# Widened queries pair by pair of heads, in a hybrid convolution and stick-breaking layer on eight cores

### Which function is being tuned?

```python
proj = jnp.einsum('bsd,de->bse', h_res, w_in[layer])
b_c, c_c, h_c, z_c, q, k, v, z_a = jnp.split(proj, 8, axis=-1)
conv_out = jax.nn.silu(z_c) * _short_conv(b_c, c_c, h_c, conv_w[layer])
attn_out = jax.nn.silu(z_a) * _stick_breaking_attention(q, k, v)
mix = jnp.concatenate([conv_out, attn_out], axis=-1)
sub = jnp.einsum('bse,ed->bsd', mix, w_out[layer])
h_res = _layer_norm(DEEPNORM_ALPHA * h_res + sub, ln_gain[layer], ln_bias[layer])

# in _stick_breaking_attention, for each block of 128 queries
z = jnp.einsum('bhqd,bhkd->bhqk', qb, kb)
neg_log_keep = jnp.where(strict, jax.nn.softplus(z), 0.0)
after = lax.cumsum(neg_log_keep, axis=3, reverse=True) - neg_log_keep
log_w = jax.nn.log_sigmoid(z) - after
w = jnp.where(strict, jnp.exp(log_w), 0.0)
outs.append(jnp.einsum('bhqk,bhkd->bhqd', w, vb))
```

### Which lines change?

The widened queries are made one pair of heads at a time, over all eight chunks of the model width. Pairs 0 and 1 are made in the eighth unit, ahead of its pieces 3 and 4, and pairs 2 and 3 in the ninth unit, ahead of pieces 3 and 4. Each pair waits only for its own two transposes, by a semaphore of its own. Their high and low parts lie by pair, and the scores read them with other strides. In steps 0 and 1 VectorE makes the low part of the next step's softplus ahead of the minimum and clamp of the step after it. ScalarE's queue issues two of the first loads and no longer three, and in two places one piece of fill moves to the neighbouring half step.

```diff
-HALF_PIECES = [..., 6, 7, 4, 4, 16, 7, 10, 3, 16, 7, 6, 6, ...]
+HALF_PIECES = [..., 6, 6, 5, 4, 16, 7, 10, 3, 16, 6, 7, 6, ...]
...
-KQ_PIECES = (0, 3)
+KQ_PLACES = [(NPRE - 2, 3), (NPRE - 2, 4), (NPRE - 1, 3), (NPRE - 1, 4)]
...
-        kq_hi = k_all[:, NKT - 1, :, :, :].rearrange("p i a t -> p (i a) t")
-        kq_lo = [t[:, :, BANK:WIDE] for t in (sp_hi, sp_lo, wt_hi, wt_lo)]
+        kq_hi = k_all[:, NKT - 1, :, :, :].rearrange("p i a t -> p (i a t)").rearrange("p (a r t) -> p a r t", a=PAIRS, r=2)
+        kq_lo = parts[:, :, :, BANK:WIDE]
...
-        ACT_LOADS = [LOAD["w", G_V, chunk, 0] for chunk in range(2 * HP - 1)]
+        ACT_LOADS = [LOAD["w", G_V, chunk, 0] for chunk in range(HP)]
...
-                        .then_inc(keys_turned, 16)
+                        .then_inc(keys_turned[pair], 16)
...
-            def absorbed_queries(j):
-
-                if j == 0:
-                    for u in [UNITS.index(("q", i)) for i in range(2)]:
-                        pe.wait_ge(proj_free[bank(u)], taken(u))
-                    pe.wait_ge(keys_turned, 16 * 2 * PAIRS)
-                if j >= 2:
-
-                    pe.wait_ge(kq_low_done, j - 2 + 1)
-                for c in range(2):
-                    for i, (a, q) in enumerate(((w_hi, q_hi), (w_hi, q_lo), (w_lo, q_hi))):
-                        for pair in range(PAIRS):
-                            for parity in range(2):
-                                rows_h, first = head_rows(parity), c * HW + pair * LATE
-                                last = mm(arg[j % 2][:, parity * BANK + first:parity * BANK + first + LATE],
-                                          a[rows_h, KT_SLOTS[pair], 2 * j + c, :], q[rows_h, pair, OWN - LATE:OWN],
-                                          start=(c == 0 and i == 0 and pair == 0), stop=(i == 2), skip_group_check=True)
+            def absorbed_queries(pair):
+
+                if pair % 2 == 0:
+                    u = UNITS.index(("q", pair // 2))
+                    pe.wait_ge(proj_free[bank(u)], taken(u))
+                pe.wait_ge(keys_turned[pair], 16 * 2)
+                if pair >= 2:
+
+                    pe.wait_ge(kq_low_done, pair - 2 + 1)
+                for i, (a, q) in enumerate(((w_hi, q_hi), (w_hi, q_lo), (w_lo, q_hi))):
+                    for c in range(DCH):
+                        for parity in range(2):
+                            rows_h, first = head_rows(parity), parity * BANK + c * LATE
+                            last = mm(arg[pair % 2][:, first:first + LATE], a[rows_h, KT_SLOTS[pair], c, :],
+                                      q[rows_h, pair, OWN - LATE:OWN],
+                                      start=(c == 0 and i == 0), stop=(i == 2), skip_group_check=True)
...
-            for u in range(SIDE_BY_SIDE, NPRE - 1):
+            for u in range(SIDE_BY_SIDE, NPRE):
                 for piece in range(PIECES):
+                    for pair, place in enumerate(KQ_PLACES):
+                        if place == (u, piece):
+                            absorbed_queries(pair)
+                    if (u, piece) == (NPRE - 1, PIECES - 1):
+                        scores(0)
                     unit_piece(u, piece)
...
                 background(point(n, 1))
+                if n + 2 < ABSORBED:
+
+                    softplus_low(n + 1)
                 if n + 2 < NS:
                     hide_future(n + 2)
                     clamp(n + 2)
                 background(point(n, 2))
-                if n + 1 < NS:
+                if ABSORBED <= n + 2 and n + 1 < NS:
                     softplus_low(n + 1)
```

More of the change, by code:

```diff
@@ L152 @@
 SILU_STEP = 11
-HALF_PIECES = [3, 9, 2, 2, 5, 7, 1, 8, 3, 11, 4, 6, 9, 8, 12, 10, 4, 11, 4, 6, 7, 4, 4, 16, 7, 10, 3, 16, 7, 6, 6, 10, 0, 10, 2, 9, 2, 5, 7, 10, 2, 7, 2, 6, 1, 11, 0, 1]
+HALF_PIECES = [3, 9, 2, 2, 5, 7, 1, 8, 3, 11, 4, 6, 9, 8, 12, 10, 4, 11, 4, 6, 6, 5, 4, 16, 7, 10, 3, 16, 6, 7, 6, 10, 0, 10, 2, 9, 2, 5, 7, 10, 2, 7, 2, 6, 1, 11, 0, 1]
 LATER = {('bz', 3): 3, ('v', 1, 2, 1): -2, ('v', 1, 2, 0): 1, ('v', 0, 1, 1): 2, ('v', 0, 2, 1): 1, ('bz', 1): 2, ('h', 3): -1, ('k', 0, 0): 2, ('bz', 0): 1, ('za', 0): 2, ('k', 2, 2): 3, ('v', 0, 1, 0): -1, ('k', 3, 1): 1, ('k', 1, 1): -1, ('h', 2): -1, ('c', 1): -1, ('h', 1): 1, ('o', 0): 2, ('c', 3): -1, ('c', 2): 1, ('o', 1): -2, ('k', 1, 2): 1, ('bz', 2): -1, ('v', 0, 0, 0): -1}
@@ L454, in layer_program @@
         sp = sb("sp", [PART, 2, WIDE], F32)
-        sp_hi = sb("sp_hi", [PART, 2, WIDE], F16)
-        sp_lo = sb("sp_lo", [PART, 2, WIDE], F16)
+        parts = sb("parts", [PART, PAIRS, 2, WIDE], F16)
+        sp_hi, sp_lo, wt_hi, wt_lo = (parts[:, i, :, :] for i in range(PAIRS))
         wt = sb("wt", [PART, WIDE], F32)
-        wt_hi = sb("wt_hi", [PART, 2, WIDE], F16)
-        wt_lo = sb("wt_lo", [PART, 2, WIDE], F16)
         u_conv = sb("u_conv", [PART, 2, NTB, RUN_H], F32)
@@ L514, in layer_program @@
         z_ready, arg_ready = sem("z_ready"), sem("arg_ready")
-        keys_turned = sem("keys_turned")
+        keys_turned = [sem(f"keys_turned{pair}") for pair in range(PAIRS)]
         kq_made, kq_high_done, kq_low_done = sem("kq_made"), sem("kq_high_done"), sem("kq_low_done")
@@ L638, in high_low_place, with kq_bank @@
             return tuple(v[:, t, first:first + 2, g * HW:(g + 1) * HW] for v in (v_hi, v_lo))
[L641 to L647, removed]
+        def kq_bank(pair):
+            return arg[pair % 2][:, :].rearrange("p (r t) -> p r t", r=2)
         def load(queue, i):
@@ L813, in absorbed_scores @@
                 if n < 2:
-                    pe.wait_ge(kq_low_done, SUB)
+                    pe.wait_ge(kq_low_done, PAIRS)
                 else:
@@ L819, in absorbed_scores @@
                 for c in range(DCH):
-                    hi, lo = (t[:, :, c % 2 * HW:(c % 2 + 1) * HW].rearrange("p r (a t) -> p r a t", t=LATE)
-                              for t in kq_places(c // 2))
+                    hi, lo = (t[:, :, :, c * LATE + STEPS[n][2]:(c + 1) * LATE].rearrange("p a r t -> p r a t")
+                              for t in (kq_hi, kq_lo))
                     for i, (a, q) in enumerate(((xt_hi, hi), (xt_hi, lo), (xt_lo, hi))):
-                        last = mm(seen(arg[n % 2][:, :], n), a[:, tile, c, keys], q[:, :, :, STEPS[n][2]:LATE],
+                        last = mm(seen(arg[n % 2][:, :], n), a[:, tile, c, keys], q,
                                   start=(c == 0 and i == 0), stop=(c == DCH - 1 and i == 2), skip_group_check=True)
@@ L917, in _ @@
                         unit_piece(u, piece)
-            for u in range(SIDE_BY_SIDE, NPRE - 1):
+            for u in range(SIDE_BY_SIDE, NPRE):
                 for piece in range(PIECES):
-                    unit_piece(u, piece)
[L921 to L927, removed]
+                    for pair, place in enumerate(KQ_PLACES):
[3 more added lines that the diff above has]
+                        scores(0)
+                    unit_piece(u, piece)
             scores(1)
@@ L1011, in take_unit, with absorbed_queries_high @@
                     .then_inc(proj_free[bank(u)], 1)
-            def absorbed_queries_high(j):
-                act.wait_ge(kq_made, j + 1)
-                nc.scalar.activation(kq_places(j)[0], kq_bank(j), ACT.Copy, scale=1.0 / W_SCALE).then_inc(kq_high_done, 1)
+            def absorbed_queries_high(pair):
+                act.wait_ge(kq_made, pair + 1)
+                nc.scalar.activation(kq_hi[:, pair, :, :], kq_bank(pair), ACT.Copy, scale=1.0 / W_SCALE)\
+                    .then_inc(kq_high_done, 1)
             def gates():
@@ L1104, in _ @@
                     split_high(i)
+                for pair in range(PAIRS):
+                    if KQ_PLACES[pair][0] == slot + NPRE:
+                        absorbed_queries_high(pair)
                 if slot == -1:
-                    for j in range(DCH // 2):
-                        absorbed_queries_high(j)
                     act.wait_ge(consts_done, N_CONSTS)
@@ L1178, in take_unit, with absorbed_queries_low @@
                         .then_inc(proj_free[bank(u)], 1)
[L1180 to L1185, removed]
+            def absorbed_queries_low(pair):
+                dve.wait_ge(kq_high_done, pair + 1)
+                stt(out=kq_lo[:, pair, :, :], in0=kq_bank(pair), scalar=1.0 / W_SCALE, in1=kq_hi[:, pair, :, :],
+                    op0=ALU.mult, op1=ALU.subtract).then_inc(kq_low_done, 1)
             def hide_future(n):
@@ L1297, in _ @@
                     split_low(i)
+                for pair in range(PAIRS):
+                    if KQ_PLACES[pair][0] == slot + NPRE:
+                        absorbed_queries_low(pair)
                 if slot == -1:
-                    for j in range(DCH // 2):
-                        absorbed_queries_low(j)
                     hide_future(0)
```

### Where does the old version spend its time?

How to read it: one execution, slowest core, us unless ns; L and a number is a source line. 1 busy time by engine, 2 the same in 40 slices (tenths; PEclk the granted TensorE clock), 3 DMA queues, 4 the chain that set the end, 5 groups by cost and what they waited for, 6 DMA issues and landing times.

```text
span 323.6 us, 7702 instructions; the slowest of 8 cores (318.8 to 323.6 us)
## 1 busy us (share of the span) xinstructions
PE 306.2 (95%) x3350; PEld 213.7 (66%) x3350; DVE 216.2 (67%) x341; ACT 188.8 (58%) x259; POOL 50.0 (15%) x49
## 2 busy tenths in 40 slices
PE   6797996999999999999999999999999999999991
PEld 3586882665458867688885578565876577884440
DVE  3468982357558566465666888498578898877076
ACT  4467671337457645726556867976578577566221
POOL 2000000001001112102021012212421312322203
PEclk9999999699999999999999999999999999999997
DMA  5999998702526401213342235140324231000003
GB/s 144 267 316 325 322 176 162 261 4 67 194 65 196 134 2 67 65 67 78 121 132 67 74 124 136 63 132 8 124 65 132 68 130 68 2 2 0 2 0 131
DMA packets 20866, 36.32 MB, mean 112 GB/s; under 512 B 10080, under 2 KB 12128, under 8 KB 20832
## 3 DMA queue, kind: packets, MB, share of 16 engines
q1 hardware_dynamic: 20400, 35.43, 38.4%
q10 hardware_dynamic: 432, 0.39, 0.4%
HBM read 32.68 MB, written 1.05 MB: 104 GB/s over the span
## 4 chain that ended last, share of the span: by engine, by line
PE 75%; DMA 8%; SPq 7%; DVE 6%; ACT 1%; issue 1%; DVEq 0%; ACTq 0%
PE proj L784 54%; PE arg L873 4%; PE arg L823 4%; DMA v_all<-in_w_blocks_dram 4%; SPq L684 4%; PE arg L847 4%; PE o_acc L904 4%; DMA k_all<-in_w_blocks_dram 3%; SPq L666 3%; PE sums L859 2%; PE arg L954 2%; PE arg L805 1%; DMA w_lo<-w_lo 1%; DVE stats L1363 1%; DVE w_lo L1160 1%
## 5 line engine op out<-in xcount | busy, mean ns | idle before, releaser
L1424 POOL TENSOR_TENSOR wt_lo<-wt,wt_hi 128x640 f16<-128x640 f32 (+11 forms) x24 | 39.7, 1653 | 233.4 <-ACT wt_hi L1064 233.4
L784 PE MATMUL proj<-w_hi,xt_hi 128*128 128x256 f16 x224 | 61.2, 273 | 3.1 <-DVE w_lo L1160 3.0
L784 PE MATMUL proj<-w_lo,xt_hi 128*128 128x256 f16 x224 | 61.1, 273 | 0.0
L784 PE MATMUL proj<-w_hi,xt_lo 128*128 128x256 f16 x224 | 61.1, 273 | 0.0
L784 PE MATMUL proj<-xo_hi,w_hi 128*128 128x256 f16 (+1 forms) x192 | 53.3, 278 | 1.7 <-DVE w_lo L1160 1.7
L784 PE MATMUL proj<-xo_hi,w_lo 128*128 128x256 f16 (+1 forms) x192 | 53.2, 277 | 0.0
L784 PE MATMUL proj<-xo_lo,w_hi 128*128 128x256 f16 (+1 forms) x192 | 53.2, 277 | 0.0
L1160 DVE SCALAR_TENSOR_TENSOR w_lo<-raw,w_hi 128x1024 f16<-128x1024 f32 (+2 forms) x35 | 38.3, 1099 | 9.0 <-ACT w_hi L983 8.8
L1236 DVE SCALAR_TENSOR_TENSOR sp<-sums,sp 1x160 f32<-1x160 f32 (+10 forms) x84 | 27.6, 328 | 18.8 <-PE sums L859 17.7
L1046 ACT ACTIVATE sp_hi<-sp 128x640 f16<-128x640 f32 (+11 forms) x24 | 19.4, 808 | 32.7 <-DVE sp L1236 28.7
L784 PE MATMUL proj<-xt_hi,w_hi 128*128 128x512 f16 x96 | 37.2, 387 | 0.1
(11 more groups left out here) (156 smaller groups left out, 551.7 us busy)
## 6 DMA issues: line engine op xcount, KB each, us to landing
raw<-in_w_blocks_dram SPq DMA_DIRECT2D x24, 512.0 KB, 4.2
raw<-in_x_blocks_dram SPq DMA_DIRECT2D x8, 512.0 KB, 3.6
raw<-in_w_out_dram SPq DMA_DIRECT2D x8, 512.0 KB, 3.6
k_all<-in_x_blocks_dram SPq DMA_DIRECT2D x2, 512.0 KB, 12.6
v_all<-in_w_blocks_dram SPq DMA_DIRECT2D x2, 512.0 KB, 14.5
k_all<-in_w_blocks_dram SPq DMA_DIRECT2D x2, 512.0 KB, 15.8
v_all<-in_x_blocks_dram SPq DMA_DIRECT2D x2, 512.0 KB, 15.7
raw<-in_x_own_rows_dram SPq DMA_DIRECT2D x2, 512.0 KB, 3.2
```

Source lines behind the costliest of these rows:

```text
L784: last = mm(bank_of(u)[:, cols], lhs, rhs, start=start, stop=stop, skip_group_check=True)
L1424: nc.gpsimd.tensor_tensor(seen(wt_lo[:, n % 2, :], n), seen(wt[:, :], n), seen(wt_hi[:, n % 2, :], n), ALU.subtract).then_inc(wtl_done, 1)
```

### What were the times without the change?

| | us |
|---|---|
| time, median of 3 runs | 324.03 (322.79 to 341.03) |
| the profiled execution's own time | 325.35 |
| its span on core 0, the slowest | 323.6 |
| spans of cores 1 to 7 | 319.6, 322.1, 321.0, 322.0, 318.8, 320.2, 319.0 |
| TensorE busy, core 0 | 306.2 (95%) |
| VectorE, ScalarE, GpSimd busy | 216.2, 188.8, 50.0 |
| TensorE busy from 160 to 300 us | 139.7 of 140 |
| granted TensorE clock of core 0, 52 to 56, 56 to 60, 60 to 64, 64 to 68 us | 1.00, 0.50, 0.65, 1.00 |

### What was predicted before the run?

TensorE was taken to bound the kernel, busy for 306.2 of 323.6 us. The terms 3.1 + 3.1 + 0.3 - 0.4, about 6.1 us on core 0, led to 318.0 us, range 316.0 to 321.3 us.

### Faster or slower?

Run time went down by 1.1%.

| | before | after |
|---|---|---|
| time, median, us | 324.03 | 319.91 |
| ratio, 95% interval | | 0.989 [0.986, 0.993] |
| profiled execution: its time, us | 325.35 | 319.91 |
| its slowest core | core 0, 323.6 | core 2, 318.2 |
| its spans, mean of 8 cores, us | 320.8 | 315.8 |

The change makes the kernel faster by 1.1%, 0.7 to 1.4%. Executions in which the cores of one die ran at a clearly lower clock are left out of every ratio and mean in this document.

The account below looks back on a forecast made before the run.

Parts of the forecast that it names:

- The idle time of 3.1 us goes away: Ninth unit, ahead of the widened queries: TensorE's wait for the last of eight transposed key weights vanishes, 3.1 us.
- The clock behind it stays full: After that wait, TensorE should run through at full clock, where 0.50 was granted from 56 to 60 us.
- its term for the clock: Ninth unit: 96 small and nine further matmuls at full clock take about 1.4 and 1.9 us, saving 3.1 us.
- cores with a smaller gain would not be the slowest: Cores whose clock fell for a shorter time gain nearer to 5 us, but are not the slowest.
- The waits for the low part, 0.3 us: The low part of the softplus, made earlier, takes away a wait of TensorE: 0.3 us gained.
- More changes between large and small matmuls, 0.4 us: Eighth and ninth units: TensorE switches more often between large and small matmuls, 0.4 us lost.
- Transposes that land late, as the way to end slower: Transposes of pairs 0 and 1 land late, stall splits, clock falls twice: about 2 us, 326 us; no own chance.

### Why was the prediction right about the mechanism and too large in size?

The forecast was 318.0 us (316.0 to 321.3), 6.0 us under 324.03; measured were 319.91 us, 4.1 us under it.

**The main cause.** The kernel gains because TensorE no longer waits, with all of the widened queries at once, for the last of eight DMA transposes. With that wait put back into the changed kernel the stretch from the eighth unit to the first scores went from 13.9 back to 17.7 us on the mean core and the time to 323.67 us (one execution); with a wait for each pair, and all four pairs in the ninth unit as before the change, it was 13.2 us; and with the three side changes undone (the earlier low part, the moved fill, the queue of one load) it stayed at 13.9 us, the time at 0.990 of before. Of the 4.0 us that the middle lost on the mean core, 3.1 are the wait itself and 1.5 to 1.6 the clock behind it; 0.6 are given back in the new places.

**The idle time of 3.1 us goes away.** Right: in the profiled execution no core waits for a transpose after the change. The earlier place of pairs 0 and 1 in the eighth unit was not needed for it, though; the semaphore for each pair did it.

**The clock behind it stays full.** Right: granted 1.00 from 50 to 64 us on all cores, and 48 small matmuls at 0.81 us each time. Filling the hole with 14 matmuls that nobody reads, in the kernel before, kept the clock as well, so the idle time lowered it. The half clock is read from the trace directly: in the kernel before, matmuls of 512 columns start every 0.43 us at a granted clock of 0.50 (59.87, 60.30, 60.72 us) and every 0.215 us at 1.00. These are the levels of 1.2 and 2.4 GHz. The Trainium skill, "TensorE: Matmul & The Clock Gate", in its section "Wait — 56ns, not 53.3ns?", has start-to-start times of 426.7 and 215.7 ns for 512 columns at the two levels; the trace agrees.

**The step that failed is the sum, in its term for the clock and in what it was taken from.** The prediction added 3.1 us of lost clock to 3.1 us of waiting, from core 0 of the one profiled execution, and came to about 6.1 us off 324. For that core the total nearly holds: its middle was 19.2 us and is 13.9 us now, and with 0.9 us of the tail that makes 6.2 us. The clock term was a little large even there. At full clock the same 96 small and nine large matmuls take 1.51 and 2.05 us (measured with the hole filled), not 1.4 and 1.9, which makes 2.9 us. And the 3.15 us that the prediction has between the end of the eighth unit and the last landing count from the issue of that transpose; it landed 3.0 us after the unit's end.

But core 0 was the worst core of an unusually slow execution: it had the half clock for 6.8 us, six others for 3.4 us, and core 6 not at all behind the transposes. That execution took 325.35 us, and the sum was taken off the median of 324.03 us; off 325.35 us it gives 319.3 us. Its slowest span was 323.6 us; over 13 later executions of the same kernel the slowest span is 321.5 us and the mean core 319.6 us, where the profiled execution has 320.8. None of its eight cores kept a mean clock of 0.995, while 28 of 104 cores in those 13 did, with spans of 318.4 us on average against 320.0 us of the others. The mean clock is a rough mark, as it counts every fall: that of core 6 is 0.992 for a fall at 31.7 us, ahead of this stretch. Filling the hole, which took the fallen clock away by itself, brought only 0.3% [0.1, 0.5], about 1 us. The term was 3.1 us in the prediction, 1.5 us on the mean core of the profiled executions, and about 1 us in the time. Over all executions the mean core gained 3.7 us and the slowest core 3.7 us (321.5 to 317.8).

**The prediction held that cores with a smaller gain would not be the slowest.** Wrong. Before, the wait and the clock decided: core 6 began its eighth unit latest, at 48.55 us, but it idled only 2.4 us and kept its clock, had a middle of 15.7 us and was not among the four slowest. Now the end is the start of the eighth unit plus 269 us, on every core. With the starts of that execution before, this puts core 6 last, at 317.6 us, though it gains least of all (2.6 us), and core 0 at 317.4 us. In the profiled execution after the change the slowest core is again the one whose eighth unit began last (49.05 us, behind splits that waited for a load), 2.35 us behind the mean.

**The waits for the low part, 0.3 us.** Right in kind, undersized: the tail lost 0.9 us. Two waits of the triangle went, of 0.29 and 0.24 us. Laid side by side from the first scores on, the matmuls of the changed kernel with the three side changes undone fall behind at just these two places, by 0.50 us at 25.9 us and by a further 0.42 us at 168.6 us. The first is the step whose low part is made earlier, the second stands just behind the second moved piece of fill. The early low part and the two moved pieces were only undone together, so which of them removed which wait is read from the places, not shown.

**More changes between large and small matmuls, 0.4 us.** Right in size: with all pairs at two places of the ninth unit the middle is 13.22 us against 13.87 us, 0.6 us less, and half of that is another thing. TensorE of the changed kernel waits 0.33 us ahead of the first scores for the low part of the last pair. The prediction had that wait at half a microsecond "as now" and so at nothing; before the change it was at most 0.12 us. What is left for the changes is 0.3 us.

**Transposes that land late, as the way to end slower.** It did not happen: in the profiled execution of the changed kernel without the side changes, one core waited 0.3 us for one.

### What carries over to other kernels?

A hole in front of TensorE costs its length, and then perhaps the clock for some microseconds more (here 1.5 us of time on the mean core, 2.9 us on the worst); the cure with the most effect here was a semaphore for each producer in place of one count for all of them. When eight cores scatter, the profile shows one draw: compare its slowest span and its clocks with those of the other executions before a gain is read off its worst core, and take the gain off the time of the same execution. And once a common late event is gone, the next gate sets the slowest core, here the arrival of the inputs, so sum the new path from there for the latest core.

### What did the runs show of the hardware that was not expected?

**A standstill at one place of TensorE's program.** With all pairs made in the ninth unit and a wait for each pair, five of eight cores stood still for 0.6 to 2.3 us within the first scores, on all five after exactly 17 of 24 matmuls, with no semaphore to wait for. In the kernel before with 14 more matmuls ahead, three cores stood still there for 0.12, 0.25 and 0.59 us, on all three after 4 of the 24. Thirteen matmuls earlier in the scores, with 14 more ahead of them, is nearly the same instruction counted from the start: 1201 and 1203 matmuls and weight loads stand ahead of it. On core 6 of the first of these kernels the DMA engines were busy throughout before it (share 1.05 from 56 to 60 us).

The trace shows what arrives there. DMA queue 8 moves blocks of 16 KiB of the kind "instruction", 26 of them on each core, whose TensorE has 6700 matmuls and weight loads. All eight standstills ended 1.1 to 1.5 us after one of these blocks had landed. On core 6 it landed at 61.4 us, when TensorE had stood for 1.2 us already. On the 40 other cores of the six profiled executions the same block landed at least 1.5 us before the place was reached, and none stood still; in the changed kernel, with pairs made in the eighth unit too, it was 6.2 us or more. So the standstill goes with instructions that arrive late. This is read from the order in time over 48 cores; no run moved such a block by itself. The Trainium skill, "Runtime: NRT & Kernel Launch", section "Instruction fetch mechanics", says that the sequencer fetches its program in blocks over a DMA queue of its own; the 26 blocks in the trace agree.

**What idle time did to the clock.** Behind the transposes, cores that idled 0.6, 2.4 and 2.6 us kept 1.00; the 13 that idled 2.7 to 3.9 us were granted 0.50 for 3.4 or 6.8 us, mostly after the work had begun again. The length does not decide alone: behind the standstill of 2.3 us described above the clock fell to 0.50 as well, for 3.4 us (0.91 on average from 60 to 64 us and 0.66 from 64 to 68 us).
